# A two-block transformer kernel with gathered experts: raw rows transposed, scales at the projections' copies, output sums moved, and buffers shifted from weights to gathered rows

### What is the reference?

```python
def first_block(x, ...):
    h = rms_norm(x, mix_norm_g)                       # x / sqrt(mean(x*x) + 1e-6) * gain
    proj = h @ w_in                                   # latents, q, k, v, forget logits, gates
    ...                                               # attention of 16 + 16 heads
    x = x + (merged * sigmoid(gate + b_gate)) @ w_out
    h2 = rms_norm(x, ffn_norm_g)
    return x + peer_ffn(h2, w_peer_q, sub_keys, u, v)

def peer_ffn(h, w_q, sub_keys, u, v):                 # u, v: (16384, 2048)
    q = h @ w_q                                       # 8 heads, two halves of 128
    scores = q . sub_keys; experts = top 16 of (top 16 x top 16), for each head
    gates = softmax(top_scores)
    a = sum(h * u[experts])                           # 128 rows of u for each token
    return sum(gates * gelu(a) * v[experts])          # 128 rows of v for each token

def hybrid_layer(x, ...):                             # twice
    y = concat(diff_attention, dilated_attention, conformer_conv) @ w_out
    return layer_norm(ALPHA * x + y, ln_g, ln_b)
```

### What does the change do?

- The first pass and both expert passes transpose the raw rows of x. The first pass's norm is applied as a scale where ScalarE copies the projections (and VectorE the gate); the expert passes' norm is applied at the query copies, and the gain at the copies of the transposes. The normalised rows that the experts' dot products need are still made, while the projections run.
- The weights' loads wait until the constants have landed.
- The output sums of half 0 are moved: in its first hybrid layer they are added between the last gathered rows, in its second layer they are added after the transposes of the next pass.
- The weight ring has three buffers instead of four. There are seven row buffers instead of six, and the idle half of the normalised rows is an eighth in gathers 24 to 227 and from 256 on. The buffer of a gather is the one that was free longest.
- In layer 1, the middle latent-head groups have two gate units instead of one before the output units.

```diff
@@ -24,7 +24,7 @@
 LAT = 512
 LC = LAT // P
 UNIT = 2048
-RING = 4
+RING = 3
 NEG = -1.0e30
...
 SLOTS = PH * TOPK
-NB = 6
+NB = 7
...
@@ -67,7 +67,14 @@
 MIX2 = [[20, 37, 59], [43, 36, 49]]
 
 
-BUF = [n % 5 if n < 15 else (n - 10) % NB for n in range(2 * TT * SLOTS)]
+def allowed(n):
+
+    return list(range(NB - 1)) + ([NB - 1] if n >= 15 else []) + ([NB] if 24 <= n < 228 or n >= 256 else [])
+
+
+BUF = []
+for _n in range(2 * TT * SLOTS):
+    BUF.append(min(allowed(_n), key=lambda b: max([m for m in range(_n) if BUF[m] == b], default=b - NB - 1)))
 PREV = [max([m for m in range(n) if BUF[m] == BUF[n]], default=None) for n in range(2 * TT * SLOTS)]
...
@@ -81,7 +88,7 @@
         if GROUPS[g] == "fox":
             o += [(name, g, q) for name in ("q", "k", "v") for q in range(4)] + prev + gate
         elif g < N1 - 1:
-            o += [(name, g, 0) for name in ("q", "r", "k", "v")] + gate[:1] + prev + gate[1:]
+            o += [(name, g, 0) for name in ("q", "r", "k", "v")] + gate[:2] + prev + gate[2:]
         else:
             o += [(name, g, 0) for name in ("q", "r", "k", "v")] + gate + prev
...
+        def row_buf(n):
+
+            b = BUF[n]
+            return rows[:, b, :] if b < NB else hrow[:, 1 - n // (2 * SLOTS), :]
+
         bgrow = rows[:, 0:2, :].rearrange("p a d -> p (a d)")
 
 
...
@@ -346,7 +359,7 @@
                 k, b = s % SLOTS, BUF[n]
                 dve.wait_ge(row_in[b], 16 * ARRIVALS[n])
                 if s < SLOTS:
-                    V.tensor_tensor_reduce(out=rows[:, b, :], in0=rows[:, b, :], in1=hrow[:, t, :], scale=1.0, scalar=0.0,
+                    V.tensor_tensor_reduce(out=row_buf(n), in0=row_buf(n), in1=hrow[:, t, :], scale=1.0, scalar=0.0,
                                            op0=ALU.mult, op1=ALU.add, accum_out=dots[t][:, k:k + 1]).then_inc(row_used, 1)
                 else:
...
                 link(V.tensor_tensor(x2, x2, t1, ALU.add))
-
-            def norm_x0():
-                dve.wait_ge(h_norm, 1)
-                for d in (1, 3):
-                    w = slice(512 * d, 512 * (d + 1))
-                    V.tensor_scalar(hrow[:, 0, w], x_sb[:, 0, w], rsx[:, 0:1], None, ALU.mult).then_inc(h_norm2, 1)
 
             def startup():
...
@@ -509,9 +516,11 @@
                 own.own()
                 dve.sem_inc(m_ready, 1)
 
-            def add_out(t, alpha):
+            def add_out(t, alpha, between=None):
 
                 for d in range(4):
+                    if between is not None:
+                        mix(between + 0.02 * d)
                     seen["bank"] += 1
                     dve.wait_ge(bank_done, seen["bank"])
...
@@ -614,8 +621,10 @@
                         m = i + (4 if kind == "fox" else 0)
                         if g == 0:
                             dve.wait_ge(bgrow_in, 16)
+                            dve.wait_ge(h_norm, 1)
                         dve.wait_ge(proj_ready, c + 1)
-                        link(V.tensor_tensor(gate, psP[:, c % 2, :], bgrow[:, 512 * m:512 * (m + 1)], ALU.add))
+                        link(V.scalar_tensor_tensor(out=gate, in0=psP[:, c % 2, :], scalar=rsx[:, 0:1], in1=bgrow[:, 512 * m:512 * (m + 1)],
+                                                    op0=ALU.mult, op1=ALU.add))
                         dve.sem_inc(gate_biased, 1)
                     mix(1.0)
                 take_y(CH["a", t, "gate", N1 - 1])
...
+                take_xT(split, "ffn_g", (0, 1))
                 dve.wait_ge(ssx_ready, t + 1)
                 link(V.tensor_reduce(ssum[:, t:t + 1], ssx, AX, ALU.add))
                 dve.sem_inc(ssum_ready, 1)
+                take_xT(split, "ffn_g", (2, 3))
                 dve.wait_ge(grow_in, 16 * (t + 1))
                 dve.wait_ge(rsx_ready, t + 1)
                 for d in range(4):
                     w = slice(512 * d, 512 * (d + 1))
-                    V.scalar_tensor_tensor(out=hrow[:, t, w], in0=x_sb[:, t, w], scalar=rsx[:, t:t + 1], in1=grow[t][:, w],
-                                           op0=ALU.mult, op1=ALU.mult).then_inc(h2_ready, 1)
-                take_xT(split, "copy")
+                    own.add(V.scalar_tensor_tensor(out=hrow[:, t, w], in0=x_sb[:, t, w], scalar=rsh[:, t:t + 1], in1=grow[t][:, w],
+                                                   op0=ALU.mult, op1=ALU.mult))
+                own.own()
                 mix(1.0)
                 idx3 = v3(idxu, TOPK)
                 for i in range(4):
...
@@ -722,6 +733,9 @@
                     take_xT(split, "copy")
                 else:
                     take_xT(split, "ln")
+                if r == 3:
+                    add_out(0, 0.0)
+                    layer_end(1, 0, 2)
                 mix(early[0])
                 dve.wait_ge(chunk_taken, CH["b", l, t, "glu", 0] + 1)
                 V.tensor_tensor(u_n, u_n, glu_n, ALU.mult).then_inc(h_gated, 1)
@@ -785,8 +799,17 @@
                 dve.wait_ge(chunk_taken, CH["b", l, t, "pw", 0] + 1)
                 link(V.tensor_tensor(mN, q_raw, gate, ALU.mult))
                 dve.sem_inc(m_ready, 1)
-                mix(1.0)
-                add_out(t, ALPHA if l == 0 else 0.0)
+                if r == 1:
+                    add_out(t, ALPHA, 0.92)
+                    mix(1.0)
+                    layer_end(l, t, r)
+                elif r == 2:
+                    mix(1.0)
+                else:
+                    add_out(t, ALPHA if l == 0 else 0.0)
+                    layer_end(l, t, r)
+
+            def layer_end(l, t, r):
                 layer_stats(t, r)
                 if r < 4:
                     layer_rs(t, r)
@@ -836,9 +859,11 @@
                     pool.wait_ge(ids_ready, 4 * t + s // 32 + 1)
                 if n == 15:
                     pool.wait_ge(ids_ready, 4)
+                if BUF[n] == NB and NB not in BUF[:n]:
+                    pool.wait_ge(xt_done, 12)
                 if PREV[n] is not None:
                     pool.wait_ge(row_used, PREV[n] + 1)
-                pool.indirect_dma_start(out=rows[:, b, :], out_offset=None, in_=a["peer_u" if s < SLOTS else "peer_v"],
+                pool.indirect_dma_start(out=row_buf(n), out_offset=None, in_=a["peer_u" if s < SLOTS else "peer_v"],
                                         in_offset=bass.IndirectOffsetOnAxis(ap=eid[t][:, k:k + 1], axis=0)).then_inc(row_in[b], 16)
 
             def conv(l, t, step):
@@ -875,6 +900,7 @@
         @block.sync
         def _(sp):
             sp.dma_start(x_sb[:, 0, :], a["x"][:, 0, :]).then_inc(x_in, 16)
+            sp.wait_ge(k_in, 32)
             for u, (p, row, n, how, count) in enumerate(STREAM):
                 if u >= RING:
                     _, _, _, was, reached = STREAM[u - RING]
@@ -910,18 +936,17 @@
             def norm_x(t):
 
                 own.link(A(hrow[:, t, :], x_sb[:, t, :], ACT.Square, accum_out=rsx[:, t:t + 1]))
-                if t == 0:
-                    act.wait_ge(k_in, 32)
                 own.link(rsqrt_(rsx[:, t:t + 1], rsx[:, t:t + 1], 1.0 / D, kc("eps6")))
                 if t == 0:
                     act.sem_inc(h_norm, 1)
-                for d in range(0, 4, 2 if t == 0 else 1):
-                    w = slice(512 * d, 512 * (d + 1))
-                    A(hrow[:, t, w], x_sb[:, t, w], ACT.Copy, scale=rsx[:, t:t + 1]).then_inc(h_norm, 1)
-
-            def take_xT(split, how):
-
-                for r in range(4):
+                else:
+                    for d in range(4):
+                        w = slice(512 * d, 512 * (d + 1))
+                        A(hrow[:, t, w], x_sb[:, t, w], ACT.Copy, scale=rsx[:, t:t + 1]).then_inc(h_norm, 1)
+
...
@@ -941,8 +966,6 @@
                     act.dma_start(dst, a[name]).then_inc(k_in, 16)
                 for dst, name in ((rowc[:, :], "rowc"), (posi, "positions"), (dlam, "diff_lambda"), (work[32:40, 8448:9984], "gate_bias")):
                     act.dma_start(dst, a[name]).then_inc(in_in, 16)
-                act.wait_ge(x_in, 16)
-                norm_x(0)
 
             def startup_end():
                 act.wait_ge(rope_arg, 1)
@@ -978,19 +1001,23 @@
                  A(qT, v3(psX[:, 0, :], P), ACT.Copy)).then_inc(qT_ready, 1)
 
             def layer1(t, split):
+                if t == 0:
+                    act.wait_ge(k_in, 32)
                 take_xT(split, "mix_g")
                 if t == 0:
+                    norm_x(0)
                     startup_end()
+                by = {} if t else {"scale": rsx[:, 0:1]}
                 for m, (name, junk) in enumerate((("cq", q_raw), ("ckv", k_raw))):
                     src = taken(("a", t, name, 0))
-                    A(lat[m], src, ACT.Copy)
-                    own.add(A(junk, src, ACT.Square, accum_out=ss_lat[:, m:m + 1]))
+                    A(lat[m], src, ACT.Copy, **by)
+                    own.add(A(junk, src, ACT.Square, accum_out=ss_lat[:, m:m + 1], **by))
                     own.own()
                     act.sem_inc(chunk_taken, 1)
```

(103 more changed lines are left out.)

12 lines of the change are left out of this document (5 added, 7 removed).

### What did one profiled run look like?

The page is one execution under the profiler, slowest core; times in us unless marked ns, Lnnn a source line. Parts: engine busy times, 40 slices in busy tenths (PEclk is TensorE's granted clock), DMA queues, the critical chain, the costliest instruction groups (busy, mean ns, idle before and its releaser), DMA issues.

```text
span 3308.4 us, 19064 instructions
## 1 busy us (share of the span) xinstructions
PE 2485.7 (75%) x6764; PEld 1186.4 (36%) x6764; DVE 1669.7 (50%) x2184; ACT 473.1 (14%) x1143; POOL 944.2 (29%) x643
## 2 busy tenths in 40 slices
PE   7999998955847767566878266545645579999998
PEld 3444444422323333233333123222322234444453
DVE  1101111886667577566788857665985641011101
ACT  3221222111101101110101001010100011111211
POOL 0000000244444354244323324432432314400800
PEclk9999999977978888877999698778878889999999
DMA  8787786999999999999999999999999988887876
GB/s 312 258 297 270 256 285 223 370 407 420 422 422 409 421 405 422 422 402 421 400 421 412 391 422 422 421 380 421 422 389 421 422 352 287 273 289 268 276 259 224
DMA packets 166174, 1192.40 MB, mean 360 GB/s; under 512 B 18488, under 2 KB 18744, under 8 KB 21952
## 3 DMA queue, kind: packets, MB, share of 16 engines
q1 hardware_dynamic: 90320, 644.13, 51.8%
q0 software_dynamic: 73872, 537.95, 39.3%
q10 hardware_dynamic: 1888, 9.10, 0.7%
HBM read 1189.01 MB, written 2.10 MB: 360 GB/s over the span
## 4 chain that ended last, share of the span: by engine, by line
DMA 38%; PE 37%; DVE 16%; POOL 5%; issue 4%; ACT 2%; DVEq 0%; ACTq 0%
PE psP L1202 25%; DMA rows<-in_peer_v,tk 19%; DMA rows<-in_peer_u,tk 15%; PE psO L1236 6%; DVE rows L349 5%; POOL rows L841 5%; DVE x_sb L357 4%; DMA ring<-in_w 2%; PE psO L1244 2%; DMA ring<-in_wq 1%; DVE work L373 1%; PE psX L1295 1%; PE psX L1280 1%; PE psX L1318 1%; PE psX L1214 0%
## 5 line engine op out<-in xcount | busy, mean ns | idle before, releaser
L1202 PE MATMUL psP<-ring,hT 128*128 128x512 f32 x3584 | 1636.8, 610 | 122.2 <-DMA ring<-in_w 114.0
L1202 PEld LDWEIGHTS psP<-ring,hT 128*128 128x128 f32 x3584 | 683.0, 196 | 989.1 <-issue 798.7
L841 POOL DMA_INDIRECT rows<-in_peer_u,tk x256 | 404.6, 1581 | 1229.1 <-DVEq L684 605.8
L357 DVE SCALAR_TENSOR_TENSOR x_sb<-rows,tk,x_sb 128x2048 f32<-128x2048 f32 x256 | 601.9, 2351 | 283.6 <-DMA rows<-in_peer_v,tk 259.9
L349 DVE CUSTOM_DVE_ANT_0 rows<-rows,hrow 128x2048 f32<-128x2048 f32 x256 | 580.6, 2290 | 238.2 <-DMA rows<-in_peer_u,tk 233.1
L841 POOL DMA_INDIRECT rows<-in_peer_v,tk x256 | 394.7, 1542 | 644.9 <-DVE x_sb L357 570.7
L1236 PE MATMUL psO<-ring,work 128*128 128x512 f32 x832 | 380.4, 610 | 0.5 <-DMA ring<-in_w 0.5
L1328 PE MATMUL psX<-kst,work 128*128 128x128 f32 x128 | 26.9, 349 | 269.4 <-DVEq L510 215.0
L1236 PEld LDWEIGHTS psO<-ring,work 128*128 128x128 f32 x832 | 159.9, 198 | 182.2 <-issue 181.5
L507 DVE SCALAR_TENSOR_TENSOR work<-psX,small,work 128x128 f32<-128x128 f32 x96 | 27.0, 344 | 194.7 <-PE psX L1318 194.3
L958 ACT ACTIVATE work<-work,small 128x256 f32<-128x256 f32 (+1 forms) x128 | 56.6, 443 | 475.5 <-DVEq L489 475.5
(11 more groups left out here) (318 smaller groups left out, 1543.3 us busy)
## 6 DMA issues: line engine op xcount, KB each, us to landing
ring<-in_w SPq DMA_DIRECT2D x572, 1024.0 KB, 7.7
ring<-in_wq SPq DMA_DIRECT2D x32, 1024.0 KB, 8.1
ring<-in_w SPq DMA_DIRECT2D x8, 512.0 KB, 11.3
rows<-in_peer_u,tk POOLq DMA_INDIRECT x256, 17.6
rows<-in_peer_v,tk POOLq DMA_INDIRECT x256, 18.7
x_sb<-in_x SPq DMA_DIRECT2D x2, 1024.0 KB, 6.4
rows<-in_gate_bias SPq DMA_DIRECT2D x1, 2048.0 KB, 12.7
work<-in_sub_keys ACTq DMA_DIRECT2D x2, 1024.0 KB, 9.2
```

What stands on the lines that cost most here:

```text
L357: V.scalar_tensor_tensor(out=x_sb[:, t, :], in0=rows[:, b, :], scalar=dots[t][:, k:k + 1], in1=x_sb[:, t, :], op0=ALU.mult, op1=ALU.add).t ...
L841: pool.indirect_dma_start(out=rows[:, b, :], out_offset=None, in_=a["peer_u" if s < SLOTS else "peer_v"], in_offset=bass.IndirectOffsetOnA ...
L1202: last = MM(psP[:, c % 2, 0:wide], src[:, kk, :], w[:, k, :], start=(kk == 0 and not begun), stop=(kk == 4 * nu - 1))
```

### How fast was the old version?

| | before |
|---|---|
| median of 3 runs | 3310.55 us (3309.51 to 3313.42) |
| the profiled execution's own time, and its span | 3310.15 us, 3308.4 us |
| TensorE busy | 2485.7 us (75%) |
| VectorE busy | 1669.7 us (50%) |
| ScalarE busy | 473.1 us (14%) |
| GpSimd busy | 944.2 us (29%) |
| moved by DMA | 1192.40 MB, mean 360 GB/s |
| one slot of gathered rows on VectorE, u and v | 2290 and 2351 ns |
| `cols` constants land | 10.03 us |
| wait of GpSimd for the first expert ids | 605.8 us |

### Did it help?

The kernel now needs 1.4% less time.

| | before | after |
|---|---|---|
| median | 3310.41 us (3309.51 to 3313.42, 4 runs) | 3263.05 us (3262.69 to 3264.23, 4 runs) |
| ratio | | 0.9856 (95% interval 0.9839 to 0.9873) |
| span of the profiled execution | 3308.4 us | 3260.9 us |
| moved by DMA | 1192.40 MB, mean 360 GB/s | 1192.41 MB, mean 366 GB/s |
| TensorE's wait for weights ("PE psP <- DMA ring<-in_w") | 122.6 us in 101 waits | 209.6 us in 159 waits |

A forecast was written before the change was run, and what follows sets the result against it. It took the long gather stage to be bound by DMA, with TensorE waiting at three places outside it. Terms 11.5 + 9 + 2.5 + 13 - 4 = 32 us saved gave 3278.5 us, range 3261 to 3298.

The forecast's parts named there:

- The norm leaves the path to the first expert matmul: Between the first pass's output sums and the next projection matmul: 13.9 us shrinks to about 2.5, 11.5 us saved.
- Start: At the kernel's start: matmuls begin at 13.5 us instead of 17.62, 2.5 us saved after a partial loss.
- the 1.5 us charged for this: Near unit 9, after the earlier start: 1.5 us of the gain is lost again.
- Three weight buffers: Where TensorE is bound: loads must land within two units' matmuls, 6.9 or 5.1 us; 4 us charged as lost.
- Output sums behind the transposes: Behind the last gathered row: the first matmul starts near 2699 instead of 2707.91, 9 us saved.
- Gather stage: In the DMA-bound gathers: a third of the dips, about 41 us of transfer time, gets filled, 13 us saved.
- The way to the other side: Second expert pass and neighbour: weights' DMA share a third smaller, some 50 us more, 3330 us; called unlikely, slower overall 0.04.

### Why the sign and the range were right and the sum was not

**What made the kernel faster.** The main cause of the measured 47.4 us is the reordering (raw rows transposed, weights held back at the start, output sums moved, gate units in another order), not the buffers. With every buffer as before (four of weights, six of rows) and the rest of the change kept, the kernel took 3263.38 us, against 3263.05 with all of the change. With the buffers alone, three of weights and seven of rows in the old kernel, it took 3307.44 against 3310.08, a ratio of 0.9995 (0.9986 to 1.0005). In the profiled executions, the reordering gives 46.1 us of span: 28.4 in the head (the time until the first expert ids are there, 605.8 to 577.4 us), 7.3 in the gather stage (from there to the start of VectorE's slot, its use of one row, for the last gathered row, 2088.1 to 2080.8) and 10.4 in the tail behind that (614.5 to 604.1). The buffers then take 6.6 in the head, give 19.7 in the stage and take 11.7 in the tail: a net gain of 1.4. Of the four parts of the reordering, the gate units and the second layer's sums were put back alone, both beside three weight buffers; what the raw rows, the start and the first layer's sums give is read from the traces and was not tried alone.

**Step by step.** The prediction was 3278.5 us with 3261 to 3298, a gain of 32 us. The direction and the range held; four of its terms were mis-sized, one was missing, and the errors partly cancelled. That the time lies in the range, 2 us from its lower end, is partly luck: the third weight buffer cost some 20 us more than was charged, and the gather stage gave 14 us more and the gate units 9 us more than was counted.

1. *The norm leaves the path to the first expert matmul: 11.5 us.* Right, as the trace reads. From the end of the output sums to the next projection matmul 13.95 us became 2.35, so 11.6.
2. *Missing: the gate units.* The prediction read the diff's second gate unit and gave it no term. With that part put back the kernel took 3272.06 us, 9.0 slower; TensorE then waits four times for VectorE's normalised q and k, 8.6 us in all, and the first ids come 11.7 us later, as matmuls behind two of these waits also ran at a lower granted clock (0.72 over 6 us; eight matmuls took 5.29 and 4.75 us instead of 3.60). The kernel before has the very same wait: `PE psX L1252 <- DVEq L597`, 8.6 us in four waits between 100 and 540 us. Asking the old trace for TensorE's waits in that stretch would have shown the term.
3. *Start: 2.5 us.* The first projection matmul came 5.3 us earlier (17.62 to 12.36 us), but 0.4 us of it was left at 51 us. The first unit's matmuls take 5.02 us instead of 3.61, and TensorE waits 5.9 us for the load behind the gate biases, against 2.4 before and with four weight buffers. The step that failed is the 1.5 us charged for this: it was 1.4 plus 3.5. The 3.5 belong to the third weight buffer: with the rest of the change and the old buffers the same point was reached at 48.61 us, 3.0 earlier than before. The wait also has a price behind it. The granted clock was 0.50 (1.2 GHz) from 50 to 56 us, and the next 32 matmuls took 16.34 us; with the old buffers it stayed at 1.00 (2.4 GHz), and they took 13.97. A short wait does not always leave the clock up: with four weight and seven row buffers the wait was 2.4 us too, and they took 15.67.
4. *Three weight buffers: 4 us lost.* This was the worst step. In the changed kernel with six row buffers, going from four to three weight buffers costs 23.9 us (3263.38 to 3287.23); in the profiled executions 7.0 of it lie in the head, 7.6 in the gather stage and 10.8 in the tail. The prediction judged by the landing time in the stretch where only weights are loaded (5.0 us, 7.4 at most) against two units of matmuls, 6.9 us. Behind the start of the first pass that nearly holds: from 60 to 540 us matmuls wait 0.9 us for weights. It does not hold where other loads are in flight: the weight loads on the changed kernel's chain took 9.5 to 16.1 us beside the gathers, and TensorE has one load less in hand. At the last gathered row it is then late: it still waits 2.7 us for weights of the old pass's output sums (a load issued at 2630.69, 9.50 us to landing), and 4.1 us in the new pass, where the two 1 MB loads of the layer norm's rows (6.9 and 11.4 us to landing) are in flight beside the weights. The tail is 615.8 us with three weight buffers and eight for rows, and 604.0 with four and seven. Against the kernel with the change and the old buffers (tail 604.1 us), the first matmul behind the last slot's start comes 4.5 us later (9.0 against 4.5 us), these waits are 4.1 us, and the 64 matmuls behind the longest of them (3.65 us) took 30.44 us instead of an estimated 27.7 (136 took 58.95 there), since the granted clock was 0.50 from 2678 to 2684 us against 1.00: together 11.3 of the 11.7 us.
5. *Output sums behind the transposes: 9 us.* With four weight buffers this is about right: with the rest of the change and the old buffers the first matmul behind the last slot's start comes after 4.5 us instead of 14.0, and the tail is 10.4 us shorter; the sums were not put back alone there. With three, nothing of it stays: with the sums put back ahead of the transposes the kernel took 3264.4 us against 3263.05, and both have a tail of 615.8 us. With the sums back TensorE starts 4.6 us later behind the last row and loses 4.8 us less in the next 50. In the old kernel, three weight buffers do not hurt the tail either (615.3 us against 614.5); there TensorE also starts 14.0 us behind the last slot's start, and the ring fills meanwhile. The step that failed was adding this term to a price for the ring as if the two were independent.
6. *Gather stage: 13 us.* It gave 27.0. The reasoning was right, that the stage is bound by DMA and that a gain must fill the gaps of 41 us; the share filled was not a third but two thirds (15 us are left). The two row buffers give most of it, beside three weight buffers: with six instead of eight, the kernel took 3287.23 us, and the stage 2088.4 instead of 2061.1. One more row buffer gives most already: with four weight buffers, going from six to seven rows took the kernel from 3263.38 to 3245.5 us.
7. *The way to the other side: a smaller share of the DMA for weights against eight row loads.* It did not happen in that way. A row load takes longer with eight in flight, as the loads between 2230 and 2600 us show, before and then after:

```profile
DMA to landing us min/median/max: 5.7/19.7/27.9
```

```profile
DMA to landing us min/median/max: 8.3/26.1/36.8
```

A weight load takes only a little longer: with three weight buffers, the loads of `ring<-in_w` on the chain between 1640 and 1710 us took 11.0 to 13.1 us with eight row buffers and 9.1 to 11.3 with six. The tail, where the gathers are over, is 614.9 us with six row buffers and 615.8 with eight. The Trainium skill says in "DMA: Bandwidth & Descriptors", section "Queues, rings and completion order", that each DMA engine takes turns between the queue rows that have work, packet by packet. By that rule weights would keep their turns however many rows queue beside them; the small difference in the weight loads fits it roughly, though no run here shows single turns.

**How the dips were filled.** The old trace, GB/s in 40 slices of 2.5 us from 2140 to 2240 us, where the first hybrid layer's sums and statistics held VectorE and TensorE stood idle for 34.2 us until 2189.6:

```profile
GB/s 426 419 419 413 426 423 423 419 423 419 423 419 423 419 423 419 429 423 419 397 85 0 20 308 351 380 433 419 416 426 439 419 419 423 423 426 423 419 423 419
```

The kernel with the change but the old buffers, and then the changed kernel, in the same window:

```profile
GB/s 429 426 419 419 419 423 423 180 144 410 396 433 423 429 416 423 419 419 426 419 426 423 426 426 423 419 419 423 419 423 419 423 419 423 419 419 419 426 426 423
GB/s 423 426 419 419 419 429 380 347 416 416 426 426 423 423 419 419 423 423 423 426 419 426 419 419 419 423 426 419 419 423 423 419 423 423 419 423 423 423 423 426
```

With six row loads of 1 MB in flight and 2.5 us for each (1.05 MB at 422 GB/s), the DMA runs dry after an estimated 15 us at most in which VectorE frees no row and TensorE, waiting for it, no weights. Before, the last slot ahead of the sums ended at 2180.3 us, the next one started at 2191.1, and the dip begins at 2190. The sums between slots shorten the pause and further buffers outlast it. The window moved 38.69 MB before, 40.86 MB with the change and the old buffers, and 41.91 MB in the changed kernel, so about two thirds of what was filled here came from the reordering and one third from the buffers; the moved sums were not tried alone.

### What carries over to other kernels?

Price a prefetch buffer in the stretch where its loads land slowest and at the hand-over behind it, not in the quiet one: here a load of 5 us took 9.5 to 16 us beside the gathers, and the fourth weight buffer was worth 24 us beside six row buffers. Trade buffers one at a time and measure both neighbours, since four of weights and seven of rows (3245.5 us) beat both the old split (3263.38) and the new one (3263.05). Before summing a diff, give each of its hunks a term, and ask the old trace for the waits of the bottleneck engine at each one: the smallest hunk here, two numbers in the order of the gate units, was worth 9 us. Count a wait of TensorE at more than its length where the granted clock falls behind it.

### What did the runs show that was not expected?

- Two gains on one stretch need not add. The reordering, with the output sums behind the transposes, shortens the tail by 10.4 us beside four weight buffers, and putting these sums back beside three changes nothing.
- The last row buffers have quickly falling value: beside four weight buffers the seventh gives 18.3 us of stage (2080.8 to 2062.5), while three weight buffers with eight row buffers have a stage of 2061.1 us, 1.4 less than four with seven.
- The DMA engines held 420 to 422 GB/s over most of two milliseconds of loads from HBM, weights and gathered rows together.
